# The unused bytes behind each row of the streamed weights: 640 in place of 512

### What does this kernel compute?

```python
def swiglu(h, w_in, w_out):
    gate, up = jnp.split(h @ w_in, 2, axis=-1)
    return (jax.nn.silu(gate) * up) @ w_out
...
for l in range(DEPTH):                       # DEPTH = 2
    x = x + 0.5 * swiglu(rmsnorm(x, norm_g[l, 0]), ffn_w_in[l, 0], ffn_w_out[l, 0])
    h = rmsnorm(x, norm_g[l, 1])
    if l % 2 == 0:
        m, ha, hb = conv_heads_mixer(h, ...)  # one input and one output projection, two convolutions
    else:
        m, hp = pool_mixer(h, ...)            # causal means over 2/4/8/16 rows, 4 products of 256x256
    x = x + m
    x = x + 0.5 * swiglu(rmsnorm(x, norm_g[l, 2]), ffn_w_in[l, 1], ffn_w_out[l, 1])
y = rmsnorm(x, final_norm_g)
```

### What was edited?

The unused part behind each row of `stream` grows from 128 to 160 columns, from 512 to 640 bytes. The row pitch becomes 1,204,864 bytes, 8,832 beyond a multiple of 16,384. `GAP` enters at two places only: the shape of the tensor and the padding that the host puts behind the columns. The loads, their sizes, their order and all instructions of the engines stay as they are.

```diff
 FLIGHT = 2
-GAP = P
+GAP = P + P // 4
 Y_COLS = (slice(0, 3 * HALF // 8), slice(3 * HALF // 8, HALF))
```

### What does the profiler show before the change?

The page is one execution under the profiler, slowest core; times in us unless marked ns, Lnnn a source line. Parts: engine busy times, 40 slices in busy tenths (PEclk is TensorE's granted clock), DMA queues, the critical chain, the costliest instruction groups (busy, mean ns, idle before and its releaser), DMA issues.

```text
span 465.0 us, 5981 instructions; the slowest of 8 cores (463.4 to 465.0 us)
## 1 busy us (share of the span) xinstructions
PE 364.2 (78%) x2346; PEld 185.3 (40%) x2346; DVE 62.1 (13%) x199; ACT 68.5 (15%) x187; POOL 15.9 (3%) x28
## 2 busy tenths in 40 slices
PE   0998998999996689987786756657776697576885
PEld 0932236899992343322222221223222432133334
DVE  0300101110158930000000100000000310000001
ACT  2200001200185351111110100000200121000200
POOL 1000000000024400000000000000000000000000
PEclk9999999999997899999988999998989799999999
DMA  8999999999999999999999999999999999999995
GB/s 216 325 342 348 339 344 344 339 337 345 341 345 339 350 341 347 333 345 344 348 338 352 335 350 341 338 344 344 344 347 344 341 345 345 347 342 342 342 329 180
DMA packets 13059, 155.81 MB, mean 335 GB/s; under 512 B 1516, under 2 KB 2540, under 8 KB 3688
## 3 DMA queue, kind: packets, MB, share of 16 engines
q1 hardware_dynamic: 12384, 154.46, 97.0%
q10 hardware_dynamic: 648, 0.98, 0.7%
HBM read 154.85 MB, written 0.59 MB: 334 GB/s over the span
## 4 chain that ended last, share of the span: by engine, by line
DMA 98%; issue 1%; SPq 1%; PE 0%; ACT 0%; DVE 0%; ACTq 0%; DVEq 0%
DMA w_sb<-stream 98%; SPq L416 0%; PE psum L936 0%; SPq L425 0%; ACT w_sb L665 0%; ACT x_room_sb L660 0%; PE psum L947 0%; ACT rms_sb L605 0%; DVE r_sb L1154 0%; SPq L439 0%; DVEq L1153 0%; ACTq L664 0%; ACTq L604 0%; ACTq L659 0%
## 5 line engine op out<-in xcount | busy, mean ns | idle before, releaser
L776 PE MATMUL psum<-w_sb,norm_room_sb 128*64 128x512 f32 (+2 forms) x640 | 140.2, 583 | 45.6 <-DMA w_sb<-stream 40.0
L776 PEld LDWEIGHTS psum<-w_sb,norm_room_sb 128*64 128x64 f32 x640 | 49.1, 143 | 127.5 <-issue 122.9
L776 PE MATMUL psum<-w_sb,hidden_room_sb 128*64 128x512 f32 x176 | 45.6, 660 | 15.3 <-DMA w_sb<-stream 15.2
L721 PE MATMUL psum<-w_sb,norm_room_sb 128*32 128x512 f32 (+1 forms) x576 | 53.5, 522 | 4.7 <-DMA w_sb<-stream 4.7
L748 PE MATMUL psum<-hidden_room_sb,w_sb 128*128 128x96 f32 x352 | 39.7, 275 | 0.0
L748 PEld LDWEIGHTS psum<-hidden_room_sb,w_sb 128*128 128x128 f32 x352 | 39.5, 192 | 0.4 <-issue 0.4
L721 PEld LDWEIGHTS psum<-w_sb,norm_room_sb 128*32 128x32 f32 x576 | 20.4, 110 | 36.5 <-issue 33.9
L776 PEld LDWEIGHTS psum<-w_sb,hidden_room_sb 128*64 128x64 f32 x176 | 14.7, 150 | 44.2 <-issue 43.9
L1171 DVE SCALAR_TENSOR_TENSOR w_sb<-psum,r_sb,norm_room_sb 128x512 f32<-128x512 f32 (+1 forms) x9 | 6.4, 706 | 159.1 <-PE psum L776 122.0
L936 PE MATMUL psum<-w_sb,hidden_room_sb 128*64 128x128 f32 (+2 forms) x182 | 22.1, 378 | 5.2 <-DMA w_sb<-stream 5.2
L696 PE MATMUL psum<-x_room_sb,w_sb 128*128 128x96 f32 x96 | 13.1, 300 | 11.2 <-DVE x_room_sb L996 11.2
(11 more groups left out here) (113 smaller groups left out, 139.6 us busy)
## 6 DMA issues: line engine op xcount, KB each, us to landing
w_sb<-stream SPq DMA_DIRECT2D x70, 2048.0 KB, 12.2
w_sb<-stream SPq DMA_DIRECT2D x3, 1024.0 KB, 9.4
w_sb<-stream SPq DMA_DIRECT2D x2, 768.0 KB, 9.1
w_sb<-stream SPq DMA_DIRECT2D x2, 512.0 KB, 8.9
w_sb<-stream SPq DMA_DIRECT2D x2, 384.0 KB, 8.3
w_sb<-stream SPq DMA_DIRECT2D x4, 128.0 KB, 6.9
x_gains_sb<-x_gains ACTq DMA_DIRECT2D x1, 404.0 KB, 9.6
w_sb<-stream SPq DMA_DIRECT2D x1, 256.0 KB, 7.0
```

The lines of the kernel that those rows point to most:

```text
L721: mm = pe.matmul(psum[s * GROUP:(s + 1) * GROUP, EARLY_BANK[t] + g, 0:2 * width], xn[:, k, g * GROUP:(g + 1) * GROUP], weights(c, at + 2 * ...
L776: mm = pe.matmul(psum[half_rows(h), b, 0:rhs[h].shape[-1]], lhs[h], rhs[h], start=start, stop=stop)
```

### How fast was the old version?

| | |
|---|---|
| time, median of 3 runs | 468.92 us |
| time of the profiled execution | 466.76 us |
| its span, slowest core (1) | 465.0 us |
| spans of the 8 cores | 463.4 to 465.0 us |
| mean granted TensorE clock of the cores | 0.934 to 0.958 |
| PE busy, PEld, DVE, ACT, POOL (core 1) | 364.2, 185.3, 62.1, 68.5, 15.9 us |
| read from HBM, written | 154.85 MB, 0.59 MB |
| wait of the loads' issue (L425) for an earlier load | 405.8 us in 71 waits |

### What did the forecast say?

The prediction took the weights' stream, 154.46 MB through one queue at a flat rate ceiling, to bound the kernel. It added 1.4 us for off-boundary rows to 468.9 us, giving 470.3 us, range 465.5 to 475.5 us.

### Faster or slower?

The edit cost 1.1% of the run time.

With 640 unused bytes behind each row the kernel takes 473.69 us (median of 4 runs, 473.18 to 474.59), against 468.78 us for the kernel before in the same series (4 runs). The ratio is 1.0112, with a 95% interval of 1.0099 to 1.0126: slower by 1.1%, some 5 us. (The quotient of the two medians alone is 1.0105.

What follows compares the result with a forecast made beforehand.

Steps and rivals of the forecast that it cites:

- The stream sets the end: Weights' loads, 98% of the chain of waits: any change of their rate goes into the end time almost in full.
- The other spread over the 16 KB frame: Weights' rows 32 apart, which shared a frame position, now lie 4 KB apart; against a rate ceiling, about nothing.
- The way to the other side: Weights' stream: ending shared row positions lifts 343 to about 347 GB/s, giving about 463.7 us; faster by over 0.2%: chance 0.23.
- Rows off a 256-byte boundary cost rate: Weights' loads: every second row starts mid-block, its 16 KB piece touching 65 blocks for 64; 1.4 us entered.
- The term that failed: Price of off-boundary rows in the weights' stream: at most 3.3 us over 428 us, entered as 1.4 us.
- The discount: Off-boundary price in the weights' stream: somewhat under half of the at most 3.3 us taken, 1.4 us, without a pricing row.
- the bound: Weights' stream, 12 to 440 us: if time went by blocks, half of 1/64, 0.78%, at most 3.3 us.
- The upper end: Whole kernel's time: the range's top, 475.5 us, leaves room for memory blocks larger than 256 bytes.

### Why the forecast had the direction and missed the size

The main cause, shown: with a row pitch that is no multiple of 256 bytes, rows begin in the middle of a 256-byte block (counted from the start of the tensor), and that alone costs 1.1% of a kernel that waits for its weights' stream all the time. Moving all rows by 128 bytes at the old pitch costs it too: 1.11% (477.03 against 471.4 us); moving every second one, 1.14% (476.23 against 471.2 us); moving all by 256 bytes cost nothing (ratio 0.9993); and putting the change's odd rows back on the boundary took its loss away (ratio 0.9989). The kernel went from 468.8 to 473.7 us, ratio 1.0112.

- The stream sets the end, so a change of its rate goes into the time almost in full: right. The chain that ended last was 98% DMA before and 97% after; the DMA engines' share was 1.00 in both of the stretches that the forecast read (12 to 244 us). The single slices, from which it took "99% or more", say only 90% or more, which changes nothing here. After the change the rate in the stretch from 128 to 244 us fell from 343 to 339 GB/s on core 1 (-1.2%), and the time rose by 1.1%.
- The other spread over the 16 KB frame gives about nothing: right. With that spread kept and the odd rows aligned the kernel took 471.23 us against 471.4 us (-0.1%, interval -0.22% to -0.01%).
- The way to the other side, a faster stream of 347 GB/s and 463.7 us because rows no longer share a position: it did not happen; the rates fell on every core. A spread over 64 positions with aligned rows (768 unused bytes) gave 0.3%, so such a gain may exist, but at a quarter of the 1.2% that was allowed, and that kernel's rates (340 to 343 GB/s from 128 to 244 us) were no higher than those of the kernel with all rows moved by 256 bytes, which gained nothing.
- Rows off a 256-byte boundary cost rate: right, and the kernels above show it. The Trainium skill, page "DMA: Bandwidth & Descriptors", section "Bandwidth", on how a descriptor splits, says that a read transaction, of up to 256 bytes, must start on a 256-byte boundary, and that the bytes fetched before the start are unused but still cost beats. In the runs the boundary of 256 bytes agrees (128 bytes off: +1.11%; 256 bytes off: nothing). The measured size is another: by its rule, an estimate, 16 KB off the boundary would be 65 transactions for 64 and 516 beats for 512, +1.6% or +0.8% with all rows off and half of that with every second, where the runs show 1.1% for both.
- The term that failed is the price of the rows off the boundary. It was put at "at most 3.3 us", half of 1/64 of the stream's 428 us, and "somewhat under half" of that, 1.4 us, was entered, for 470.3 us. Measured were 4.9 us (468.78 to 473.69). Both parts of the term were off. The discount had no row behind it; without it the forecast would have been 472.2 us. And the bound counted added blocks in proportion to the moved rows, where every second row costs as much as all rows do.
- The measured time lay inside the forecast range (465.5 to 475.5 us), but that owes something to luck. The upper end was to leave room for blocks larger than 256 bytes, and there are none to be seen: with all rows moved by 256 bytes, off every 512-byte boundary, nothing was lost. The room was needed because the term for 256 bytes was too small. The direction, too, had a chance of 0.40 beside 0.37 for no change.
- It is no fixed price of a DMA engine for such a transfer. In a kernel whose loads ran on two engines at 54 GB/s per core, with rows 64 to 127 off the boundary, transfers of 16 KB followed each other at 608.9 ns in both engines' chains; no kernel with two engines and aligned rows was run beside it. At some 340 GB/s the mean transfer went from 761 ns before to 767 ns after the change (+0.8%), and more idle time lies between the transfers: the loads' packets fill 97.0% of the 16 engines' span before and 96.4% after. Even there the median transfer did not become longer (675 ns before, 671 after); the slow end did (5% of them over 1,149 ns before, over 1,184 after). In the later series on one chip the three kernels with aligned rows average 767 to 768 ns, with 5% over 1,153 to 1,165 ns, and the one with all rows off the boundary 772 ns, with 5% over 1,189 ns. So the loss appears where many transfers compete. Which shared part they compete for, and whether the added blocks are what burdens it, no run shows.

Left open: why 64 rows off the boundary cost as much as 128. The kernel with rows 64 to 127 off it, which was to tell whether it matters which rows they are, also changed the number of engines (2,886 us) and gave no answer. Why 768 bytes are 0.3% better than 512 is open too.

### What carries over to other kernels?

Where a kernel waits for a DMA stream all the time, make the pitch of its rows in DRAM a whole number of 256-byte blocks, padding included; here 512 and 768 bytes are fine (471.4 and 470.6 us on the same chip) and 640 bytes lose 1.1%, as much as all rows moved by 128 bytes do. Where a stream is the whole critical path, price an effect on its rate at the stream's full length, and take no discount that no row supports. Two edits that look alike can hold two causes, the alignment and the spread; moving the start of all rows at an unchanged pitch separates them in one run.

### What did the runs show of the hardware?

- The ceiling of some 343 GB/s per core with all eight cores reading lies below 16 times the pace of one engine. With two engines at work a core moved 54 GB/s, and 16 KB in 608.9 ns are 26.9 GB/s per engine; 16 of them at this pace would be 430 GB/s (an estimate; no run had 16 engines undisturbed). At full load the mean transfer of 16 KB takes 761 ns, 25% longer, though over a third of them still take only 608 to 612 ns.
- Row starts off a 256-byte boundary cost 1.1% of the time, whether it is every row (1.0111) or every second one (1.0114), and lengthen the slowest transfers and not the median one.
- A source written as 2 x 64 rows put the load of the 128 rows on 2 of the 16 engines and made the kernel 6.1 times as long (2,886 us); 64 x 2 rows ran at full pace (471.23 us; their queue was busy for 97% of 16 engines' span).
